# Hybrid decoder layer on eight cores: output weights in other homes, rotations and whole turns from POOL to VectorE

## The chip, the cores and the metric

The kernel runs on all eight NeuronCores of one Trainium2 chip. Each core takes one prompt of 2048 positions and 16 samples of 8 positions, so 2176 rows of width 1024, and the whole set of weights; the cores exchange nothing. The metric is the device time in microseconds of the slowest core. A core has TensorE (PE, with its weight loads as PEld), VectorE (DVE), ScalarE (ACT), GpSimd (POOL) and SyncE (SP), which here only issues transfers.

## The reference

```python
xn   = rms_norm(x, norm_mix)
b_g, c_g, xc, u = split(xn @ w_in)            # 4 x 512 channels
conv = b_g * causal_conv3(c_g * xc)
# S5: 32 groups of 16 channels, 64 complex states each
h_t  = lam_bar * h_{t-1} + b_bar @ u_t
y    = Re(c_mat @ h_t) + d_skip * u
z    = gelu(y);  ssm = z * sigmoid(z @ w_glu + b_glu)
x    = x + concat(conv, ssm) @ w_out
hn   = rms_norm(x, norm_ffn)
x    = x + (silu(hn @ w_gate) * (hn @ w_up)) @ w_down
y    = rms_norm(x, norm_final)
```

The convolution inputs and the states at the end are outputs too.

## The kernel before

Every engine runs a hand-written program; semaphores order them, and each wait names the event it needs. The rows of a core lie in 17 tiles of 128 positions. Matmuls over positions use five chunks of 436 columns (the last has 432). PSUM is eight banks, taken in turn.

*Stages.* Normalise x, transpose it into XT, and project with 16 weight tiles of 128 columns (WIN, six slots, tile numbers m): m=12 to 15 give u (UB), 8 to 11 give xc, 4 to 7 give c, and 0 to 3 give b. Then comes a loop over i = 0 to 3, 128 channels of each part in a pass. On PE a pass is `bm(i-1)` (the b projection), `y_out(i-1)`, four chunks of `cx(i+1)` (xc and c projections), `e_prompt(i+1)` (eight positions of a block folded into its states) and the last chunk of `cx`. After it come `bm(3)`, `e_sample`, `y_out(3)`, the gate matmuls (`glu`), the output projection (`w_out`, 17 tiles, two halves of eight matmuls each; its transposes `tr(1, t)` follow three tiles behind), 22 gate/up blocks and the down projection.

*The scan.* A complex recurrence is made real by a rotation. Its tables are SIN and COS, two buffers each, j%2. ACT writes angles as turns (`angles`), DVE rounds them to whole turns (`turn`, into COS), a subtraction takes the whole turns off (`unturn`, SIN - COS into SIN), and ACT makes cosine and sine from the rest (`sines`). DVE then works through `scan_part(j, hk, 0..4)` for two halves hk: part 0 multiplies the PSUM result by cosine and sine, part 1 adds, part 2 scans (four scans of 256 steps), part 3 multiplies the scan's S1 by the cosine into S2 (event `cm`), and part 4 makes z from S2 and from S3 = S1 * sine. That last product is `back(j, hk)` on POOL (event RTP); part 4 waits for it:

```python
e.wait_ge(*LV(("cm", j, hk)))
e.wait_ge(*RTP((j, hk)))
```

Among these parts DVE's program has `vx` (c * xc out of PSUM; it frees the bank that `cx` wants), `mix` (b * convolution) and `taps` (the convolution, whose end `bm` waits for). DVE's order is written out, and so is ACT's.

*POOL* has `unturn`, `back`, some table work at the start (the memsets of KT and CH, casts into CH), and the queue of cast transfers: WIN, WGLU, WOUT, gate/up and down weights. Its queue is one list: WIN loads 10 to 15 stand between the `back`s, WGLU behind the last `back`, and the eight WOUT loads behind `e_sample` (event ES), as WOUT's homes lie on BLT, which `e_sample` reads.

*SP* loads x, later again as the residual tiles X2 (eight slots): two after the rotations of j=2, two after those of j=3, four after the last sample result, and one more for each tile that is done. PE waits for all eight WOUT tiles before `w_out(0)`; DVE adds X2 to the projection and waits for each tile.

Of the kernel before, what the change touches and what calls it, by code (L numbers as in the profile page):

```python
# [10 lines left out]
BF16 = mybir.dt.bfloat16  # L11
# [5 lines left out]
D = 1024  # L17
# [6 lines left out]
NCP = 256  # L24
# [56 lines left out]
def program(counts, known):  # L81
# [22 lines left out]
    with ExitStack() as st, nc.allow_non_contiguous_dma(reason="small param layouts"):  # L104
# [6 lines left out]
        def sig(name):  # L111
            return Sig(st.enter_context(nc.semaphore("s_" + name)), counts.setdefault(name, {}), known)
# [4 lines left out]
        BLT = T("BLT", 87040, [128, 4, 8, 2, 128], BF16)  # L117
        WOUT = [T("WOUT%d" % k, 87040 + k * 2048, [128, D], BF16) for k in range(8)]
        VX = [T("VX%d" % i, 103424 + i * 10880, [128, 10, NC_]) for i in range(2)]
        XR = [T("XR%d" % i, o, [128, D]) for i, o in enumerate((103424, 107520, 111616, 115712, 174848, 178944))]  # L120
        X2 = [T("X2_%d" % i, 133888 + i * 4096, [128, D]) for i in range(4)]
        X2 += [T("X2_%d" % (4 + i), 103424 + i * 4096, [128, D]) for i in range(4)]
        XN = [T("XN%d" % i, o, [128, D], BF16) for i, o in enumerate((119808, 121856, 158944, 192384))]
# [96 lines left out]

        PP, CHP, RTP = (sig(n) for n in ("pp", "chp", "rtp"))
        BK = Banks()
# [30 lines left out]
        def tensor(e):  # L253
# [211 lines left out]
            for q in range(5):  # L465
                glu(q)
            e.wait_ge(*LDWO(7))
            for t in range(NTILE):
# [16 lines left out]
        def scalar(e):  # L485
# [44 lines left out]
            def angles(j):  # L530
                e.wait_ge(*PV("clr" if j == 0 else "cli"))
                if j >= 2:
                    e.wait_ge(*LV(("cm", j - 2, 1)))
                    e.wait_ge(*RTP((j - 2, 1)))
                for k in range(4):
                    pr = 4 * j + k
                    e.activation(out=SIN[j % 2][:, k, :], in_=IOTA, func=AF.Copy, scale=F8[:, pr:pr + 1]).then_inc(
                        TBA.sem, TBA.up(("a", j, k)))

            def sines(j):  # L540
                c, s = t3(COS[j % 2]), t3(SIN[j % 2])
                e.wait_ge(*PP(("turn", j)))
                e.activation(out=c, in_=s, func=AF.Abs).then_inc(TBA.sem, TBA.up(("abs", j)))
                e.wait_ge(*TBA(("abs", j)))
                e.activation(out=c, in_=c, func=AF.Sin, scale=-TWO_PI, bias=HPI).then_inc(TBA.sem, TBA.up(("cos", j)))
                e.activation(out=s, in_=s, func=AF.Sin, scale=TWO_PI).then_inc(TBA.sem, TBA.up(("sin", j)))
# [189 lines left out]
        def vector(e):  # L736
# [63 lines left out]
            def turn(j):  # L800
                e.wait_ge(*TBA(("a", j, 3)))
                e.tensor_scalar(out=t3(COS[j % 2]), in0=t3(SIN[j % 2]), scalar1=MAGIC, scalar2=MAGIC, op0=ADD,
                                op1=SUB).then_inc(TBV.sem, TBV.up(("r", j)))

            def vx(j, q):
                lo, hi = CH5[q]
                b = BK.of["pj", 4 + j, q]
                e.wait_ge(*PJ((4 + j, q)))
                e.wait_ge(*XCA((j, q)))
                if j == 1 and q == 0:  # L810
                    e.wait_ge(*TR((0, 16, 1)))
                if j >= 2 and q == 0:
                    e.wait_ge(*HAL(("o", j - 2)))
                e.tensor_tensor(out=flat(VX[j % 2])[:, 2 * NC_ + lo:2 * NC_ + hi], in0=PSUM[:, b, 0:hi - lo],  # L814
                                in1=XC[(5 * j + q) % 2][:, 0:hi - lo], op=MUL).then_inc(VXV.sem, VXV.up((j, q)))
# [19 lines left out]
            def scan_part(j, hk, part):  # L835
# [27 lines left out]
                if part == 3:  # L863
                    e.wait_ge(*LV(("sc", j, hk)))
                    e.tensor_tensor(out=f4(S2), in0=f4(S1), in1=cb, op=MUL).then_inc(LV.sem, LV.up(("cm", j, hk)))  # L865
                if part == 4:
                    e.wait_ge(*LV(("cm", j, hk)))
                    e.wait_ge(*RTP((j, hk)))
                    if hk == 0:
# [65 lines left out]
            tt(f4(CLR), f4(CLR), f4(CLP), SUB, "clr", "clr0")  # L935
            turn(0)
            e.wait_ge(*PP("clq"))
            tt(f4(CLI), f4(CLI), f4(CLQ), ADD, "cli", "cli0")
            turn(1)
            for q in range(5):  # L940
                vx(0, q)
# [6 lines left out]
            for i in range(4):  # L948
# [15 lines left out]
                if i == 3:  # L964
                    taps(3, 1)
                    taps(3, 0)
                scan_part(i, 0, 4)
                scan_part(i, 1, 0)
                scan_part(i, 1, 1)
# [65 lines left out]
            for f in range(NF):  # L1035
                for q in range(5):
                    lo, hi = CH5[q]
                    b = BK.of["gu", f, q, 1]
                    if f == 15 and q == 0:
                        for u in range(12, 16):  # L1040
                            e.wait_ge(*STX[u % 8](u))
# [20 lines left out]
        def gpsimd(e):  # L1062
# [15 lines left out]

            def unturn(j):
                e.wait_ge(*TBV(("r", j)))  # L1080
                e.tensor_tensor(out=t3(SIN[j % 2]), in0=t3(SIN[j % 2]), in1=t3(COS[j % 2]), op=SUB).then_inc(
                    PP.sem, PP.up(("turn", j)))

            def back(j, hk):
                sn = SIN[j % 2][:, 2 * hk:2 * hk + 2, :].unsqueeze(1).to_broadcast([128, 2, 2, NCP])
                e.wait_ge(*LV(("sc", j, hk)))
                e.tensor_tensor(out=f4(S3), in0=f4(S1), in1=sn, op=MUL).then_inc(RTP.sem, RTP.up((j, hk)))  # L1087

# [34 lines left out]
            e.tensor_tensor(out=f4(CLQ), in0=c4(O_CI), in1=l4(L9R), op=MUL).then_inc(PP.sem, PP.up("clq"))  # L1123
            unturn(0)
            for n in range(6, 10):
# [9 lines left out]
            for e_ in range(2):  # L1135
# [6 lines left out]
                e.wait_ge(*CHP("last" if e_ else (1, e_)))  # L1142
            unturn(1)
            for i in range(4):
                back(i, 0)
                if 0 < i < 3:
                    unturn(i + 1)
                for n in ((10, 11), (12, 13, 14), (15,), ())[i]:
                    load_win(n)
                back(i, 1)  # L1150
            e.wait_ge(*PJ((11, 4)))
            e.wait_ge(*PJ((7, 4)))
            for k in range(4):
                e.dma_start(out=WGLU[:, k, :], in_=wglu_d[k]).then_inc(LDGLU.sem, LDGLU.up(k, 16))
            e.wait_ge(*ES("es"))
            for k in range(8):
                e.dma_start(out=WOUT[k][:, :], in_=wout_d[k]).then_inc(LDWO.sem, LDWO.up(k, 16))
            e.wait_ge(*YP((3, 7)))
# [7 lines left out]
            e.wait_ge(*XNV((1, 16)))  # L1166
            for t in (9, 10, 11, 16):
                e.wait_ge(*STX[t % 8](t))
# [6 lines left out]
        def sync(e):  # L1175
# [20 lines left out]
            for t in range(4, NTILE):  # L1196
# [4 lines left out]
                LDCC.sem, LDCC.up(0, 16))  # L1201
            e.wait_ge(*LV(("cm", 2, 1)))
            e.wait_ge(*RTP((2, 1)))
            load_x2(0)
            load_x2(1)
            e.wait_ge(*LV(("cm", 3, 1)))
            e.wait_ge(*RTP((3, 1)))
            load_x2(2)
            load_x2(3)
            e.wait_ge(*MXV((3, 4)))  # L1210
# [8 lines left out]
            e.dma_start(out=G2B[:, :], in_=g2_d.partition_broadcast(128)).then_inc(LDG2.sem, LDG2.up(0, 16))  # L1219
            for t in range(4, 8):  # L1220
                load_x2(t)
# [114 lines left out]
```

## Time and profile before

| | |
|---|---|
| time, median of 3 runs | 843.32 us (842.7 to 843.86) |
| the profiled execution | 844.2 us, span 842.7 us on core 0 |
| spans of the cores | 837.8 to 842.7 us |
| PE, DVE, ACT, POOL busy | 760.4, 374.7, 257.0, 114.7 us |
| the chain that ended last, by engine | PE 78%, DVE 9%, issue 5%, DMA 4% |
| of the chain, the transfer of WOUT | 3% |

The chain is followed backwards from the last instruction, at each step to what released it. Busy time is summed over the whole span, which has stages with different limits, so a share alone doesn't say which engine sets the time in a stage. A row of a timeline gives the start, the length, the engine, the line of the kernel, and in brackets how long the engine had stood still before it and what ended that.

### The profile page before, as it was taken

Reading aid. Unit: us, or ns where it says so; the run is one execution under the profiler, and the core shown is the slowest. Engines: PE = TensorE matmul, PEld = TensorE weight load, DVE = VectorE, ACT = ScalarE, POOL = GpSimd, SP = SyncE. Lnnn points to the kernel's source line nnn. Section 1 sums busy time; section 2 is a strip of 40 time slices with the busy share of each in tenths; the row PEclk is TensorE's granted clock in tenths of the full one; section 3 lists DMA queues with packets and bytes.
Section 4 is the critical chain, followed back from the end, with each engine's and each line's share of the span. In section 5 each row is a group of like instructions: output and inputs, shape, how many; then the busy total and the mean of one; then the engine's idle time right before and its main releaser. Section 6 shows DMA issues by size and latency. Waiting matters only on the chain.

```text
span 842.7 us, 13103 instructions; the slowest of 8 cores (837.8 to 842.7 us)
## 1 busy us (share of the span) xinstructions
PE 760.4 (90%) x4876; PEld 394.6 (47%) x4876; DVE 374.7 (44%) x524; ACT 257.0 (30%) x486; POOL 114.7 (14%) x113
## 2 busy tenths in 40 slices
PE   0279986999887999899999999999999999999996
PEld 0136543555443355455555555555555444444442
DVE  3995368999973488522222222222222213323232
ACT  5467642445316344411111111111111111111211
POOL 4640562313140000001010100001010000000000
PEclk9989998999989899999999999999999999999998
DMA  8840211102049386624232232423221042342221
GB/s 212 220 142 2 33 19 26 29 12 61 4 95 225 118 289 216 163 38 75 39 62 52 43 71 38 76 38 65 48 48 29 1 150 100 118 132 101 100 77 74
DMA packets 24253, 72.50 MB, mean 86 GB/s; under 512 B 2944, under 2 KB 3840, under 8 KB 24192
## 3 DMA queue, kind: packets, MB, share of 16 engines
q0 software_dynamic: 10368, 24.12, 17.3%
q1 hardware_dynamic: 13536, 47.38, 16.9%
q8 instruction: 41, 0.67, 0.3%
q10 hardware_dynamic: 288, 0.17, 0.1%
q14 instruction: 20, 0.16, 0.1%
HBM read 77.60 MB, written 18.17 MB: 114 GB/s over the span
## 4 chain that ended last, share of the span: by engine, by line
PE 78%; DVE 9%; issue 5%; DMA 4%; ACT 1%; POOL 1%; DVEq 0%; ACTq 0%; POOLq 0%
PE PSUM L419 39%; PE PSUM L433 19%; PE PSUM L288 8%; PE PSUM L404 7%; DMA WOUT<-wout 3%; DVE XN L782 1%; PE PSUM L268 1%; DVE S L860 1%; DMA PARA<-para 1%; PE PSUM L343 1%; PE PSUM L310 1%; DVE S L848 1%; DVE S L865 1%; DVE CA L831 1%; PE PSUM L375 1%
## 5 line engine op out<-in xcount | busy, mean ns | idle before, releaser
L419 PE MATMUL PSUM<-XT,WGU 128*128 128x436 bf16 (+1 forms) x1760 | 325.6, 348 | 2.4 <-ACT SIL L723 2.4
L419 PEld LDWEIGHTS PSUM<-XT,WGU 128*128 128x128 bf16 x1760 | 172.3, 98 | 154.8 <-issue 4.5
L1044 DVE TENSOR_TENSOR ACT<-PSUM,SIL 128x436 bf16<-128x436 f32 (+1 forms) x110 | 67.1, 611 | 254.7 <-PE PSUM L419 252.8
L433 PE MATMUL PSUM<-WD,ACT 128*128 128x512 bf16 x748 | 161.6, 379 | 1.0 <-DVE ACT L1044 1.0
L288 PE MATMUL PSUM<-XT,WIN 128*128 128x436 bf16 (+1 forms) x640 | 126.1, 357 | 14.9 <-DVE VX L814 7.6
L723 ACT ACTIVATE SIL<-PSUM 128x436 f32<-128x436 f32 (+1 forms) x110 | 58.6, 534 | 260.7 <-PE PSUM L419 260.7
L433 PEld LDWEIGHTS PSUM<-WD,ACT 128*128 128x128 bf16 x748 | 73.1, 98 | 89.5 <-issue 1.4
L288 PEld LDWEIGHTS PSUM<-XT,WIN 128*128 128x128 bf16 x640 | 62.7, 100 | 75.4 <-issue 25.9
L404 PE MATMUL PSUM<-WOUT,MIX 128*128 128x512 bf16 x272 | 63.9, 392 | 7.6 <-DMA WOUT<-wout 7.6
L268 PE MATMUL PSUM<-IDB,XN 128*128 128x128 bf16 x272 | 23.4, 239 | 42.3 <-DVE XN L782 41.6
L1054 DVE TENSOR_TENSOR X1R<-PSUM,X1R 128x512 f32<-128x512 f32 x34 | 23.5, 692 | 84.5 <-PE PSUM L433 84.5
L487 ACT ACTIVATE JNK<-X1R 128x1024 bf16<-128x1024 f32 x17 | 18.0, 1058 | 138.4 <-DVE X1R L1054 138.4
L1073 POOL DMA_DIRECT2D WGU<-wgu x22 | 11.7, 531 | 348.8 <-PE PSUM L419 260.2
L404 PEld LDWEIGHTS PSUM<-WOUT,MIX 128*128 128x128 bf16 x272 | 26.7, 100 | 38.9 <-issue 11.8
L268 PEld LDWEIGHTS PSUM<-IDB,XN 128*128 128x128 bf16 x272 | 19.4, 107 | 48.4 <-issue 44.4
L782 DVE SCALAR_TENSOR_TENSOR XN<-XR,RS,G1B 128x1024 bf16<-128x1024 f32 x17 | 34.4, 2073 | 1.2 <-DVE RS L772 1.1
L1026 DVE TENSOR_TENSOR X<-PSUM,X 128x512 f32<-128x512 f32 x34 | 23.4, 688 | 22.7 <-PE PSUM L404 22.7
L1087 POOL TENSOR_TENSOR S<-S,SIN 128x1024 f32<-128x1024 f32 x8 | 19.9, 2485 | 89.9 <-DVE S L860 89.9
L487 ACT ACTIVATE XN<-X 128x1024 bf16<-128x1024 f32 x17 | 18.0, 1058 | 43.3 <-DVE X L1026 41.4
L504 ACT CAST XT<-PSUM 128x512 bf16<-128x512 f32 x43 | 23.6, 603 | 13.1 <-PE PSUM L268 13.0
L375 PE MATMUL PSUM<-UB,KT 128*128 128x272 bf16 x144 | 22.8, 286 | 2.6 <-DVE ZPO L879 2.0
L1059 DVE SCALAR_TENSOR_TENSOR YO<-X1R,RS,G3B 128x1024 f32<-128x1024 f32 x17 | 21.8, 1285 | 2.7 <-DVE RS L772 2.4
(131 smaller groups left out, 546.5 us busy)
## 6 DMA issues: line engine op xcount, KB each, us to landing
WGU<-wgu POOLq DMA_DIRECT2D x22, 512.0 KB, 5.1
XR<-x SPq DMA_DIRECT2D x17, 512.0 KB, 5.7
X<-x SPq DMA_DIRECT2D x17, 512.0 KB, 5.3
x_s<-X SPq DMA_DIRECT2D x17, 512.0 KB, 3.5
X1R<-x_s SPq DMA_DIRECT2D x17, 512.0 KB, 4.3
y<-YO SPq DMA_DIRECT2D x17, 512.0 KB, 2.9
WD<-wd POOLq DMA_DIRECT2D x22, 256.0 KB, 5.9
WIN<-win POOLq DMA_DIRECT2D x16, 256.0 KB, 6.9
```

What stands on the lines that cost most here:

```text
L268: mm = e.matmul(PSUM[:, b, kk * 128:(kk + 1) * 128], lhsT=XN[i][:, k * 128:(k + 1) * 128], rhs=IDB[:, :], start=True, stop=True)
L288: mm = e.matmul(PSUM[:, b, 0:hi - lo], lhsT=WIN[i][:, k, :], rhs=XT[:, k, lo:hi], start=(k == 0), stop=(k == 7))
L375: e.matmul(PSUM[:, b, 0:NC_], lhsT=KT[:, j, tau, :], rhs=UB[j][:, (s - tau) * NC_:(s - tau + 1) * NC_], start=(tau == 0), stop=False, skip ...
L404: mm = e.matmul(PSUM[:, b, :], lhsT=MIX[k][:, t * 128:(t + 1) * 128], rhs=WOUT[k][:, half * 512:(half + 1) * 512], start=(k == 0), stop=(k ...
L419: mm = e.matmul(PSUM[:, b, 0:hi - lo], lhsT=WGU[f % 3][:, gi, k, :], rhs=XT[:, k, lo:hi], start=(k == 0), stop=(k == 7))
L433: mm = e.matmul(PSUM[:, b, :], lhsT=ACT_[f][:, t * 128:(t + 1) * 128], rhs=WD[f][:, half * 512:(half + 1) * 512], start=(f == 0), stop=(f ...
L487: e.activation(out=junk, in_=x, func=AF.Square, accum_out=SS[ci][:, t:t + 1]).then_inc(SQ.sem, SQ.up((ci, t)))
L504: e.copy(out=XT[:, hh * 4:hh * 4 + 4, t * 128:(t + 1) * 128], in_=PSUM[:, b, :].rearrange("p (k c) -> p k c", k=4)).then_inc(XTA.sem, XTA. ...
L723: e.activation(out=SIL[n % 2][:, 0:hi - lo], in_=PSUM[:, b, 0:hi - lo], func=AF.Silu).then_inc(SLA.sem, SLA.up((f, q)))
L782: e.scalar_tensor_tensor(out=XN[u % 4][:, :], in0=XR[u % 6][:, :], scalar=RS[0][:, u:u + 1], in1=G1B[:, :], op0=MUL, op1=MUL).then_inc(XNV ...
L1044: e.tensor_tensor(out=ACT_[f][:, lo:hi], in0=PSUM[:, b, 0:hi - lo], in1=SIL[(5 * f + q) % 2][:, 0:hi - lo], op=MUL).then_inc(ACV.sem, ACV. ...
L1054: e.tensor_tensor(out=xs, in0=PSUM[:, b, :], in1=xs, op=ADD).then_inc(Y1V.sem, Y1V.up((t, half)))
```

## The change

WOUT's eight tiles get homes that come free earlier: tiles 0 to 3 on COS0 and SIN0, 4, 5 and 6 on WIN slots 4, 5 and 2, tile 7 on the end of VX0. X2 takes COS1, SIN1, BLT and the place of CA3. All four `unturn` and all eight `back` (now event `sm`) move to DVE, and the waits follow. POOL's queue is written anew, with WOUT and WGLU between the passes. SP loads two X2 tiles after the last rotation and six after the last sample result.

```diff
-        WOUT = [T("WOUT%d" % k, 87040 + k * 2048, [128, D], BF16) for k in range(8)]
+        WOUT = [T("WOUT%d" % k, o, [128, D], BF16) for k, o in enumerate(
+            (133888, 135936, 137984, 140032, 162560 + 4 * 2048, 162560 + 5 * 2048, 162560 + 2 * 2048, 112128))]
-        X2 = [T("X2_%d" % i, 133888 + i * 4096, [128, D]) for i in range(4)]
-        X2 += [T("X2_%d" % (4 + i), 103424 + i * 4096, [128, D]) for i in range(4)]
+        X2 = [T("X2_%d" % i, o, [128, D]) for i, o in enumerate(
+            (142080, 146176, 87040, 91136, 95232, 99328, 103424, 107520))]
...
             def angles(j):
                 if j >= 2:
-                    e.wait_ge(*LV(("cm", j - 2, 1)))
-                    e.wait_ge(*RTP((j - 2, 1)))
+                    e.wait_ge(*LV(("sm", j - 2, 1)))
...
             def sines(j):
-                e.wait_ge(*PP(("turn", j)))
+                e.wait_ge(*TBV(("t", j)))
...
         def vector(e):
+            def unturn(j):
+                e.wait_ge(*TBV(("r", j)))
+                e.tensor_tensor(out=t3(SIN[j % 2]), in0=t3(SIN[j % 2]), in1=t3(COS[j % 2]), op=SUB).then_inc(
+                    TBV.sem, TBV.up(("t", j)))
...
                 if part == 3:
                     e.wait_ge(*LV(("sc", j, hk)))
                     e.tensor_tensor(out=f4(S2), in0=f4(S1), in1=cb, op=MUL).then_inc(LV.sem, LV.up(("cm", j, hk)))
+                    e.tensor_tensor(out=f4(S3), in0=f4(S1), in1=sn, op=MUL).then_inc(LV.sem, LV.up(("sm", j, hk)))
                 if part == 4:
-                    e.wait_ge(*LV(("cm", j, hk)))
-                    e.wait_ge(*RTP((j, hk)))
+                    e.wait_ge(*LV(("sm", j, hk)))
...
             turn(0)
+            unturn(0)
...
             turn(1)
+            unturn(1)
...
                 scan_part(i, 0, 4)
+                if 0 < i < 3:
+                    unturn(i + 1)
                 scan_part(i, 1, 0)
...
-                    if f == 15 and q == 0:
-                        for u in range(12, 16):
+                    if f == 12 and q == 0:
+                        for u in range(10, 16):
                             e.wait_ge(*STX[u % 8](u))
...
         def gpsimd(e):
-            unturn(0)
...
-            unturn(1)
             for i in range(4):
-                back(i, 0)
-                if 0 < i < 3:
-                    unturn(i + 1)
                 for n in ((10, 11), (12, 13, 14), (15,), ())[i]:
                     load_win(n)
-                back(i, 1)
-            e.wait_ge(*PJ((11, 4)))
-            e.wait_ge(*PJ((7, 4)))
-            for k in range(4):
-                e.dma_start(out=WGLU[:, k, :], in_=wglu_d[k]).then_inc(LDGLU.sem, LDGLU.up(k, 16))
-            e.wait_ge(*ES("es"))
-            for k in range(8):
-                e.dma_start(out=WOUT[k][:, :], in_=wout_d[k]).then_inc(LDWO.sem, LDWO.up(k, 16))
+                if i == 3:
+                    e.wait_ge(*PJ((2, 4)))
+                    load_wout(6)
+                    e.wait_ge(*PJ((11, 4)))
+                    e.wait_ge(*PJ((7, 4)))
+                    for k in range(4):
+                        e.dma_start(out=WGLU[:, k, :], in_=wglu_d[k]).then_inc(LDGLU.sem, LDGLU.up(k, 16))
+                if i == 2:
+                    e.wait_ge(*PJ((6, 4)))
+                    load_wout(4)
+                    e.wait_ge(*PJ((1, 4)))
+                    load_wout(5)
+                    e.wait_ge(*LV(("sm", 2, 1)))
+                    for k in range(4):
+                        load_wout(k)
+                    e.wait_ge(*HAL(("o", 2)))
+                    e.wait_ge(*TPV((2, 0)))
+                    load_wout(7)
             e.wait_ge(*YP((3, 7)))
             load_gu(0)
...
         def sync(e):
-            e.wait_ge(*LV(("cm", 2, 1)))
-            e.wait_ge(*RTP((2, 1)))
+            e.wait_ge(*LV(("sm", 3, 1)))
             load_x2(0)
             load_x2(1)
-            e.wait_ge(*LV(("cm", 3, 1)))
-            e.wait_ge(*RTP((3, 1)))
-            load_x2(2)
-            load_x2(3)
...
-            for t in range(4, 8):
+            for t in range(2, 8):
                 load_x2(t)
```

PE's wait before `w_out` names the eighth load in the new order (tile 6), and POOL's wait ahead of the first down weights names the stores of tiles 9 and 16 instead of 9, 10, 11 and 16.

## Rows read from the trace of the kernel before

**Rows 1.** The chain that ended last: start us, length us, what.
```profile
246.59 28.79 DMA WOUT<-wout
...
293.04 3.45 PE PSUM L404 x16
```

**Rows 2.** Stretches of core 0: length, busy us by engine, PEclk, DMA share, GB/s.
```profile
147.00:180.00 33.00, 32.02 (x284) 16.96 (x284) 32.90 (x40) 15.73 (x28) 9.00 (x6) 1.00 0.15 26
...
253.00:268.20 15.20, 15.16 (x89) 7.79 (x88) 5.28 (x16) 12.99 (x21) 0.54 (x1) 1.00 1.02 224
268.20:275.70 7.50, 0.00 (x0) 0.00 (x1) 1.27 (x4) 0.63 (x2) 0.00 (x0) 0.71 1.02 225
275.70:292.60 16.90, 16.87 (x68) 7.17 (x69) 7.37 (x11) 5.62 (x10) 0.00 (x0) 0.83 0.26 99
```

**Rows 3.** Timeline of PE, core 0, 105 to 292 us.
```profile
109.00 7.50 PE L288 MATMUL PSUM<-XT,WIN 128*128 128x436 bf16 x40 [1.83 <-DVE VX L814]
...
134.83 6.24 PE L288 MATMUL PSUM<-XT,WIN 128*128 128x436 bf16 x24 [5.73 <-DVE VX L814]
...
147.62 7.51 PE L288 MATMUL PSUM<-XT,WIN 128*128 128x436 bf16 x40 [1.66 <-DVE CA L831]
...
180.49 7.51 PE L288 MATMUL PSUM<-XT,WIN 128*128 128x436 bf16 x40 [0.81 <-DVE CA L831]
...
230.33 7.51 PE L288 MATMUL PSUM<-XT,WIN 128*128 128x436 bf16 x40 [1.07 <-DVE CA L831]
...
244.16 0.39 PE L375 MATMUL PSUM<-UB,KT 128*128 128x272 bf16 x1 [1.97 <-DVE ZPO L879]
...
275.73 16.86 PE L404 MATMUL PSUM<-WOUT,MIX 128*128 128x512 bf16 x64 [7.57 <-DMA WOUT<-wout]
```

**Rows 4.** Timeline of DVE, core 0, 98 to 182 us.
```profile
125.46 1.22 DVE L865 TENSOR_TENSOR S<-S,COS 128x1024 f32<-128x1024 f32 x1
129.07 0.69 DVE L876 TENSOR_TENSOR Z<-S,S 128x510 bf16<-128x510 f32 x1 [2.39 <-POOL S L1087]
...
147.70 1.21 DVE L845 TENSOR_TENSOR S<-PSUM,COS 128x1024 f32<-128x1024 f32 x1
148.83 1.21 DVE L848 TENSOR_TENSOR S<-PSUM,SIN 128x1024 f32<-128x1024 f32 x1
...
156.59 2.65 DVE L865 TENSOR_TENSOR S<-S,COS 128x1024 f32<-128x1024 f32 x1
...
160.37 2.31 DVE L879 TENSOR_TENSOR ZPO<-S,S 128x2 f32<-128x2 f32 x1
...
170.30 3.18 DVE L865 TENSOR_TENSOR S<-S,COS 128x1024 f32<-128x1024 f32 x1
```

**Rows 5.** Timeline of POOL, core 0, 98 to 182 us.
```profile
159.99 2.66 POOL L1081 TENSOR_TENSOR SIN<-SIN,COS 128x1024 f32<-128x1024 f32 x1 [1.83 <-DVE COS L802]
...
170.03 2.37 POOL L1087 TENSOR_TENSOR S<-S,SIN 128x1024 f32<-128x1024 f32 x1 [5.76 <-DVE S L860]
```

**Rows 6.** Timeline of ACT, core 0, 85 to 290 us.
```profile
98.75 1.06 ACT L543 ACTIVATE COS<-SIN 128x1024 f32<-128x1024 f32 x1 [1.33 <-POOL SIN L1081]
```

**Rows 7.** Timeline of DVE, core 0, 19 to 110 us.
```profile
32.17 2.48 DVE L740 TENSOR_TENSOR PB<-L9R,bbr 128x2048 f32<-128x2048 f32 x1
...
104.99 3.36 DVE L802 TENSOR_SCALAR COS<-SIN 128x1024 f32<-128x1024 f32 x1 [8.53 <-ACT SIN L537]
```

**Rows 8.** Timeline of POOL, core 0, 0 to 110 us.
```profile
32.67 2.24 POOL L1118 TENSOR_SCALAR NBDI<-bbi 64x256 f32<-64x256 f32 x1 [0.17 <-POOL BDR L1116]
...
35.60 1.45 POOL L1118 TENSOR_SCALAR NBDI<-bbi 64x256 f32<-64x256 f32 x1 [0.16 <-POOL BDR L1116]
...
104.23 3.56 POOL L1131 MEMSET CH<- 128x4096 f32 x1
```

**Rows 9.** Spans of the cores.
```profile
core 6: 840.4 us, clock 0.981
```

**Rows 10.** Timeline of PE, core 6, 265 to 300 us.
```profile
273.93 16.55 PE L404 MATMUL PSUM<-WOUT,MIX 128*128 128x512 bf16 x64 [5.72 <-DMA WOUT<-wout]
```

More of the change, by code:

```diff
@@ L219, in program @@
                              "acv", "y1v", "yov", "ktv", "tbv"))
-        PP, CHP, RTP = (sig(n) for n in ("pp", "chp", "rtp"))
+        PP, CHP = (sig(n) for n in ("pp", "chp"))
         BK = Banks()
@@ L466, in tensor @@
                 glu(q)
-            e.wait_ge(*LDWO(7))
+            e.wait_ge(*LDWO(6))
             for t in range(NTILE):
@@ L1077, in load_wd, with load_wout @@
                 e.dma_start(out=WD[f][:, :], in_=wd_d[f]).then_inc(LDWD.sem, LDWD.up(f, 16))
[L1079 to L1087, printed above, removed]
+            def load_wout(k):
+                e.dma_start(out=WOUT[k][:, :], in_=wout_d[k]).then_inc(LDWO.sem, LDWO.up(k, 16))
             e.memset(idf, 1.0).then_inc(PP.sem, PP.up("idf"))
@@ L1166, in gpsimd @@
             e.wait_ge(*XNV((1, 16)))
-            for t in (9, 10, 11, 16):
+            for t in (9, 16):
                 e.wait_ge(*STX[t % 8](t))
```

## The prediction

> **What bounds the kernel now.** I read the chain that ended last first: it is TensorE nearly all the way, but one transfer stands in it, the eight tiles of the output weights, and it ends the wait in front of the output projection [rows 1]. Then I cut the span by stage. From 147 to 180 us (one pass of the state-space loop) PE is busy 32.0 of 33 us and VectorE 32.9 of 33: the two are level, and every idle microsecond of PE there is DVE's to give back. From 268.2 to 275.7 both stand still while the DMA engines are full, and the stretch behind it runs at a granted clock of 0.83 [rows 2]. Third, PE's timeline with what ended each wait: `vx` and `taps` on DVE in front of the passes (5.73, 1.66, 0.81, then 1.07 for the last `bm`), the last z on DVE in front of the last `y_out` (1.97), and the weights (7.57) [rows 3]. The reader should see there that the first 64 matmuls behind the weights take 16.86 us, while 16 later ones take 3.45 [rows 1, 3]. Last, DVE and POOL side by side, to see why DVE is so full [rows 4, 5].
>
> **The weights.** Today POOL queues them behind the last sample matmul, as their homes lie on BLT, and eight of them, with WGLU and four x tiles, share full DMA engines at 224 GB/s [rows 2]. The new homes are COS0/SIN0 (free after the `sm` of j=2), slots 4, 5 and 2 of WIN and the tail of VX0. The first gate, the last tile of m=6, opens before the pass at 180.49, the last, that of m=2, before the `bm` at 230.33 [rows 3]; so at least 38 us are left until PE wants the weights at 268.2, and the load of today takes 28.79 with the engines full [rows 1, 2]. The wait of 7.57 us goes whole. What comes due next are the residual tiles X2: two go at the last rotation, six together with G2 after the last sample result, by my estimate near 237 and 244 (the last z now ends just ahead of 244.16 [rows 3]). That is 3.5 MB, with 1 MB for the first gate/up tile, 4.5 MB in all; at 224 GB/s some 20 us, done near 264. `w_out` needs the first two tiles near 267, and each further one 3.5 us later; X2 stays hidden with 10 us to spare for all but the first. Without that cover each late microsecond would stop PE only once eight banks are full, 13.8 us after `w_out` starts. POOL's WIN loads lose their place behind the POOL multiplies and come earlier; no WIN load is waited for in any row of the chain. WGLU moves ahead with them. DVE's wait for stores moves from f=15 to f=12, and twelve of the 22 gate/up blocks still lie between the stores and it: nothing.
>
> **The clock.** Behind the 7.57 us stall the clock is granted at 0.71 and then 0.83 of full, a mix of the levels 1.2 and 2.4 GHz [rows 2]; 64 matmuls at the later pace are 64 x 3.45/16 = 13.80 us, so 3.06 us are lost there [rows 1, 3]. With PE going straight from the gate matmuls, which run at 1.00 in 253 to 268 [rows 2], it should get these back. The Trainium skill, "TensorE: Matmul & The Clock Gate", section "What's actually happening", says the same way round that the half-rate clock is the resting state and that activity lifts it; by it, too, a stall removed is worth more than its length.
>
> **The rotations.** Eight multiplies (`back`) and four subtractions (`unturn`) leave POOL and become DVE instructions of 128x1024. DVE's price for one: the rotation by the cosine at 125.46 takes 1.22, and two in a row start 1.13 apart (147.70, 148.83) [rows 4]. The other cosine rotations take 2.65 and 3.18, and each of these has a POOL multiply over it: POOL at 170.03 runs 2.37, to 172.40, and the rotation that started at 170.30 ends at 173.48, 1.08 after it. At 125.46 DVE came first, took 1.22, and then waited 2.39 for POOL's result at 129.07 [rows 4, 5]. So who comes second waits the whole instruction out. The subtraction does it too: a DVE store of two elements takes 2.31 at 160.37, and ends within 0.03 us of POOL's 159.99 + 2.66 [rows 4, 5]. Without POOL a pair costs 1.13 + 1.22 = 2.35, no more than the single rotation today. Bounds for a moved instruction: 1.13 below, 2.65 above (were the long rotations long by themselves); I take 1.13, as the row at 125.46 is the same instruction, uncovered.
>
> The rule behind it stands in the Trainium skill, "SBUF — State Buffer", section "Who interferes with whom": a VectorE instruction with two SBUF inputs and a GpSimd instruction that reads SBUF shut each other out for a whole instruction; the rows agree, 3.18 against 1.22. By the rule the sum is the one below, and without it the third rival's.
>
> Stage by stage, always on the path that sets the end:
> - Stage 0: the first z waits 2.39 for POOL and starts at 129.07; with `sm` on DVE it starts near 125.46 + 1.13 + 1.22 + 0.1 = 127.9, 1.17 earlier. `vx` behind it, for which PE waits 5.73, moves with it. The second rotation costs 3.1 to 3.2 as at 170.30, so 0.83 more by the time of `taps`. PE is ready at 145.96 - 1.17 = 144.8, `taps` at 145.6: the pass starts 2.0 earlier.
> - Stage 1: DVE gains 0.30 (2.65 - 2.35), about 2.1 - 1.13 = 1.0 on the subtraction and 0.83 (3.18 - 2.35), 2.1 in all; PE can take only its 0.81 of waiting. 0.8.
> - Stage 2: the same pattern, 0.8.
> - Stage 3: no loads of work on PE but `bm` and `y_out`. The two rotations give 0.3 each, and of what DVE gained ahead in stage 2 I take 0.3 (from nothing to 0.4, as its `mix` still waits for `bm`): 0.9, inside the waits of 1.07 and 1.97 [rows 3].
>
> That is 4.5 us. Its floor is 0, its ceiling the 2.0 + 2.1 + 2.1 + 0.9 = 7.1 that DVE frees.
>
> **The two early subtractions.** The first one held ScalarE's sines back by 1.33 us at 98.75 [rows 6]; that goes. The second is the one place where the change could hurt itself. POOL's memsets of KT and CH (3.56 for CH) come about 3.2 us earlier by my estimate, so the one of 104.23, which ended at 107.79, ends near 104.6; today it held the turn of 104.99, which took 3.36 and ended 0.56 after it [rows 7, 8]. The new turn comes at 103.7, is held to 104.6 and ends near 105.2; POOL's cast of CH then starts, and the second `unturn` comes behind it. Do such single-input POOL instructions and DVE shut each other out? At 32.67 one took 2.24 under DVE's multiply of 32.17, against 1.45 at 35.60 [rows 7, 8]. So yes: `unturn` waits out 2 us, and `vx(0,0)` comes at 108.2, as today. Bounds: 0 gained, or the 1.83 PE waits at 109.00 [rows 3]. I take 0.
>
> **Sum.** 2.0 + 0.8 + 0.8 + 0.9 + 7.57 + 3.06 = 15.1 us. The profiled run took 844.2 (span 842.7 and 1.5 around it), so it would become 829.1; the median of the runs is 843.3, 0.9 below it, and becomes **828.2**. On core 6 (span 840.4) the stall is 5.72 and the first 64 matmuls 16.55: 4.5 + 5.7 + 2.75 = 13.0 off 840.4 is 827.4, and core 0's span becomes 827.6: the cores end nearly together, and core 0 still sets the time [rows 9, 10].
>
> **The rivals.**
> 1. The stages give nothing, as PE takes each gain back in another wait. For it: PE is busy 32.0 of 33 us. Against: the waits named are DVE's. 843.3 - 10.6 = 832.7.
> 2. The clock still falls: something short stops PE at the start of `w_out`, the bank release or X2. 828.2 + 3.1 = 831.3. Against: the slack of 10 us above.
> 3. DVE becomes the bound, and the kernel gets slower: a two-input SBUF instruction on DVE costs 2.65 for itself. Ten of the twelve lie on the path after 119 us: 10 x 2.57 - 2.39 = 23.3 more, less 10.6, so 856. It decides from 1.30 us a piece on (10 x 1.30 - 2.39 = 10.6), if POOL's silence gives nothing. For it: DVE is full already. Against: 1.22 at 125.46.
> 4. The second `unturn` is not held, and `vx(0,0)` comes 1.83 earlier: 826.4. For it: the order of the two is set by 0.1 us.
> 5. The change does not bring the weights early: eight loads stand in one POOL queue behind six waits in a fixed order, and one late gate holds the rest. 843.3 - 4.5 = 838.8. Against: every gate opens before 230 [rows 3].
>
> **Chances and range.** Forecast 0.60 (828.2, give or take 1.6), rival 1 0.11, rival 2 0.09, rival 3 0.03, rival 4 0.13, rival 5 0.04. The range runs from rival 4 to rival 2, with 0.6 to 1.2 us for the runs' own spread (842.7 to 843.86) and the terms' bounds: 825.2 to 831.9; outside lie rivals 1, 3 and 5. One measurement tells about 0.2% (1.7 us) from no change. Faster 0.96, same 0.01, slower 0.03.
>
> **What would show it.** Right: no PE wait for WOUT; the first 64 matmuls of `w_out` in 13.8 us at a clock of 1.00; all cosine and sine rotations at 1.1 to 1.2, none at 2.6; no long store of two elements; PE's wait in front of `bm` gone in stages 1 and 2 and about 0.8 left in front of stage 1's pass; `vx(0,0)` still near 108.2. Wrong: a PE wait for DVE's X1 (X2 late) at `w_out`, a rotation over 1.3, a growing PE wait for `taps`, or WOUT still landing near 270.

## The result, and the profile after

The changed kernel takes 830.86 us (median of 4 runs, 829.4 to 831.82) against 843.59 for the kernel before in the same set: a ratio of 0.9851, 95% interval 0.9831 to 0.9871. A second set gave 830.73 (829.94 to 831.39), ratio 0.9842 (0.9828 to 0.9856). The forecast was 828.2 with a range of 825.2 to 831.9: faster by 12.7 us rather than 15.1. All ratios here leave out the few runs that were over 1.5% above the fastest of their kernel.

The profiled execution took 831.82, span 829.9 on core 2. The page, the chain's shares and one of its groups of instructions:

```profile
span 829.9 us, 13087 instructions; the slowest of 8 cores (825.3 to 829.9 us)
PE 758.4 (91%) x4876; PEld 394.5 (48%) x4876; DVE 373.3 (45%) x536; ACT 256.9 (31%) x486; POOL 83.1 (10%) x101
PE 88%; DVE 5%; issue 2%; DMA 2%; ACT 1%; SPq 1%; DVEq 0%; ACTq 0%
L405 PE MATMUL PSUM<-WOUT,MIX 128*128 128x512 bf16 x272 | 61.0, 379 | 0.0
```

The output weights have left the chain [rows 1], and the 272 matmuls of `w_out` have no idle time ahead of them. POOL lost 31.6 us of work, and DVE, which took on twelve instructions, was busy for 373.3 instead of 374.7: what it no longer spends waiting for POOL inside its instructions pays for the new ones.

The stretches of core 0 that answer to [rows 2] (start and end us, length, then busy us of PE, PEld, DVE, ACT and POOL, the granted clock, DMA share, GB/s):

```profile
147.00:180.00 33.00, 32.97 (x292) 17.61 (x291) 32.38 (x45) 15.72 (x28) 1.58 (x3) 1.00 0.20 32
249.20:264.10 14.90, 14.90 (x84) 7.93 (x82) 5.27 (x16) 12.93 (x21) 0.53 (x1) 1.00 0.88 240
264.10:277.80 13.70, 13.60 (x64) 6.21 (x64) 8.63 (x15) 6.29 (x12) 0.00 (x0) 1.00 0.32 118
```

In the pass PE is busy for 32.97 of 33 us, and DVE for 32.38. `w_out` follows the gate matmuls with no gap and at a clock of 1.00, the upper level of 2.4 GHz. The same in PE's timeline of core 0, which answers to [rows 3]:

```profile
109.10 7.50 PE L289 MATMUL PSUM<-XT,WIN 128*128 128x436 bf16 x40 [1.86 <-DVE VX L819]
...
133.85 6.79 PE L289 MATMUL PSUM<-XT,WIN 128*128 128x436 bf16 x24 [4.66 <-DVE VX L819]
145.83 7.51 PE L289 MATMUL PSUM<-XT,WIN 128*128 128x436 bf16 x40 [0.31 <-DVE CA L836]
174.79 10.45 PE L289 MATMUL PSUM<-XT,WIN 128*128 128x432 bf16 x56
...
226.09 7.51 PE L289 MATMUL PSUM<-XT,WIN 128*128 128x436 bf16 x40 [0.80 <-ACT MIX L593]
...
239.10 0.32 PE L327 MATMUL PSUM<-UB,BLT 32*128 32x16 bf16 x21 [2.55 <-issue]
239.59 0.39 PE L376 MATMUL PSUM<-UB,KT 128*128 128x272 bf16 x1 [0.17 <-issue]
...
264.17 13.76 PE L405 MATMUL PSUM<-WOUT,MIX 128*128 128x512 bf16 x62
```

Row by row: the wait at 109 is unchanged (1.86 for 1.83), those of 5.73 and 1.66 are 4.66 and 0.31, and `bm(1)` runs in one row with the chunk before it (174.79, no wait). The last `y_out` is put down to issue here, to PE's own instructions, but on core 0 that says little: it starts 0.37 us behind the end of DVE's last store (239.07 + 0.15), as on core 1, where that store is named as what it waited for (0.36). DVE on core 0, answering to [rows 4]:

```profile
103.61 1.86 DVE L802 TENSOR_SCALAR COS<-SIN 128x1024 f32<-128x1024 f32 x1 [5.67 <-ACT SIN L537]
105.57 2.87 DVE L807 TENSOR_TENSOR SIN<-SIN,COS 128x1024 f32<-128x1024 f32 x1
108.36 1.12 DVE L819 TENSOR_TENSOR VX<-PSUM,XC 128x436 f32<-128x436 f32 x2
...
125.55 1.23 DVE L870 TENSOR_TENSOR S<-S,COS 128x1024 f32<-128x1024 f32 x1
126.69 1.22 DVE L871 TENSOR_TENSOR S<-S,SIN 128x1024 f32<-128x1024 f32 x1
128.09 0.69 DVE L881 TENSOR_TENSOR Z<-S,S 128x510 bf16<-128x510 f32 x1 [0.18 <-DVE S L871]
...
154.81 1.21 DVE L870 TENSOR_TENSOR S<-S,COS 128x1024 f32<-128x1024 f32 x1
...
158.28 0.15 DVE L884 TENSOR_TENSOR ZPO<-S,S 128x2 f32<-128x2 f32 x1
```

All rotations are at 1.2, the store of two elements at 0.15. Only the two early instructions are long, the `turn` at 103.61 (1.86) and the `unturn` at 105.57 (2.87); in the passes they take 0.68 and 1.21.

**Where the gain stands.** One core is not the kernel. The table compares the start of each stage, after against before, in us; the means are over the eight cores, the last one from the profile of the second set, which is another execution of the same changed kernel. The terms are differences between one line and the next.

| | forecast | core 0 | mean of 8 | mean of 8, second set |
|---|---|---|---|---|
| up to the first gate matmul | -4.5 | -4.05 | -4.75 | -5.46 |
| stall before `w_out` | -7.57 | -7.51 | -7.00 | -6.54 |
| first 64 matmuls of `w_out` | -3.06 | -3.11 | -2.19 | -2.18 |
| from there to the down projection | 0 | +0.30 | +1.10 | +0.23 |
| sum | -15.1 | -14.4 | -12.8 | -13.95 |

The spans of the first pair of profiles fell by 14.4 us on core 0 and by 12.2 to 13.3 on the seven others; their mean by 12.8. Which core is the slowest changes from execution to execution. Core 0 was it in the profiled execution of the kernel before, but in only 4 of the 24 others with a span on record for each core, and in none of the 8 of the changed kernel. Over all of these the mean of the eight spans is 839.6 us before and 827.1 after: 12.5 less.

### The profile page after: what moved, and what is told of

Same layout as the page of the kernel before. It is cut to its first block, busy times and chain, and to the rows that moved or that the text cites. A ratio compares the mean times of both kernels' runs of the same rounds, so it can differ in the third digit from the quotient of the medians.

```text
span 829.9 us, 13087 instructions; the slowest of 8 cores (825.3 to 829.9 us)
## 1 busy us (share of the span) xinstructions
PE 758.4 (91%) x4876; PEld 394.5 (48%) x4876; DVE 373.3 (45%) x536; ACT 256.9 (31%) x486; POOL 83.1 (10%) x101
## 4 chain that ended last, share of the span: by engine, by line
PE 88%; DVE 5%; issue 2%; DMA 2%; ACT 1%; SPq 1%; DVEq 0%; ACTq 0%
PE PSUM L420 39%; PE PSUM L434 19%; PE PSUM L289 13%; PE PSUM L405 7%; PE PSUM L376 2%; DMA XR<-x 2%; DVE XN L782 2%; PE PSUM L394 2%; PE PSUM L269 1%; PE PSUM L381 1%; PE PSUM L311 1%; PE PSUM L344 1%; DVE PB L740 1%; SPq L1186 0%; DVE CLR L740 0%
## 5 line engine op out<-in xcount | busy, mean ns | idle before, releaser
L405 PE MATMUL PSUM<-WOUT,MIX 128*128 128x512 bf16 x272 | 61.0, 379 | 0.0
L788 DVE SCALAR_TENSOR_TENSOR XN<-X,RS,G2B 128x1024 bf16<-128x1024 f32 x17 | 21.8, 1284 | 2.1 <-DVE RS L772 0.5
```

The costliest lines, as they stand in the source:

```text
L405: mm = e.matmul(PSUM[:, b, :], lhsT=MIX[k][:, t * 128:(t + 1) * 128], rhs=WOUT[k][:, half * 512:(half + 1) * 512], start=(k == 0), stop=(k ...
```

## The experiments

Each kernel was timed against the kernel before on its own chip. The kernel before took 844.1 to 845.4 us in these sets, so gains are best compared by the ratios, which have 95% intervals; a mark such as "start of the gate matmuls" is a mean over eight cores of the profiled execution.

**The weights alone** (all rotations and subtractions on POOL, shown against the changed kernel):

```diff
+            def back(j, hk):
...
+                e.tensor_tensor(out=f4(S3), in0=f4(S1), in1=sn, op=MUL).then_inc(RTP.sem, RTP.up((j, hk)))
...
             for i in range(4):
+                back(i, 0)
+                if 0 < i < 3:
+                    unturn(i + 1)
...
```

> The new homes of the output weights and of X2 and the early loads, with all back and unturn on POOL as before. Theory of the prediction (weights 7.6 + clock 3.06, rotations 4.5, and the two add): 843.6 - 10.6 = 833.0, PE goes from the gate matmuls into w_out without a wait and the first 64 matmuls take 13.8 us. Rival (the rotations do nothing, all comes from the weights): 830.9, as the whole change.

Measured: 835.42 us, 0.9886 (0.9870 to 0.9902), by the ratio a gain of 9.6 us where 10.6 were expected. The start of the gate matmuls stands at 253.34 against 253.16 before, so the stages gained nothing, and `w_out` follows them at once at full pace. PE on core 0, with the rows for the stages and for `w_out`:

```profile
134.16 6.24 PE L289 MATMUL PSUM<-XT,WIN 128*128 128x436 bf16 x24 [5.73 <-DVE VX L815]
146.95 7.51 PE L289 MATMUL PSUM<-XT,WIN 128*128 128x436 bf16 x40 [1.67 <-DVE CA L832]
...
267.53 13.76 PE L405 MATMUL PSUM<-WOUT,MIX 128*128 128x512 bf16 x62
```

The waits of 5.73 and 1.67 are those of [rows 3]. So the new homes do all of the weights' term (the stall is 6.7 us shorter on the mean core, against 7.0 in the whole change), and the early loads need nothing from the rotations.

**The rotations alone** (homes, WOUT loads and X2 as before; POOL's queue, against the changed kernel):

```diff
...
+            e.wait_ge(*LV(("sc", 3, 1)))
+            e.wait_ge(*PJ((11, 4)))
+            e.wait_ge(*PJ((7, 4)))
+            for k in range(4):
+                e.dma_start(out=WGLU[:, k, :], in_=wglu_d[k]).then_inc(LDGLU.sem, LDGLU.up(k, 16))
+            e.wait_ge(*ES("es"))
+            for k in range(8):
+                load_wout(k)
...
```

> All rotations and subtractions on DVE, the weights and X2 in their old homes and loaded as before. Theory: the passes gain 4.2 to 4.5 us up to the end of bm(3); the weight loads start after the sample matmuls, which gain less (1 to 4 us by core, as their instructions arrive late), and take some 28 us from there, so 840 to 842. Rival (the stages give nothing): 843.6, with bm(3) where it was.

Measured: 837.74 us, 0.9905 (0.9887 to 0.9924): by the ratio a gain of 8.0 us, where 1.6 to 3.6 were expected. The gate matmuls start 4.30 earlier, as the stages' term says (4.5); the rest is that the weights' wait shrank as well. POOL's issues on core 0 in this kernel, then in the kernel before:

```profile
233.76 2.12 POOL L1150 DMA_DIRECT2D WGLU<-wglu  x4 [57.25 <-DVE S L864]
239.83 4.23 POOL L1088 DMA_DIRECT2D WOUT<-wout  x8 [3.96 <-PE PSUM L326]
```
```profile
240.80 2.19 POOL L1154 DMA_DIRECT2D WGLU<-wglu  x4
242.95 4.27 POOL L1157 DMA_DIRECT2D WOUT<-wout  x8
```

With no `back` in POOL's queue WGLU goes out at the last scan, 6 us ahead of WOUT instead of 2, and from issue to landing a WOUT tile takes 14.1 us here against 19.8 before (median of eight, core 0). That WGLU's earlier start is the reason fits these rows; no run moves WGLU alone. From the gate matmuls to `w_out` it is 18.90 against 21.79. The two halves gain 8.3 and 7.8 us by the start of the down projection and together 12.8: they share about 3 us of the weights' wait. The forecast counted them as separate terms; for the whole change that was right, for each half alone it was not.

**The products back on POOL** (only `back`; the subtractions stay on DVE):

```diff
-                    e.tensor_tensor(out=f4(S3), in0=f4(S1), in1=sn, op=MUL).then_inc(LV.sem, LV.up(("sm", j, hk)))
...
+            def back(j, hk):
...
+                e.wait_ge(*LV(("sc", j, hk)))
+                e.tensor_tensor(out=f4(S3), in0=f4(S1), in1=sn, op=MUL).then_inc(RTP.sem, RTP.up((j, hk)))
```

> The changed kernel with all eight back on POOL again, the unturn on DVE. Theory: the first pass loses what it won (1.8 to 2.0), the second and third lose nothing or little (DVE keeps 1.0 of the 0.81 that PE can take), the last one 0.6 to 0.9: 833.3 to 833.8, rotations by the cosine at 2.65 and 3.18 again. Rival (PE bound, nothing moves): 830.9. Rival (each microsecond of DVE counts): 835.4.

Measured: 834.9 us, 0.9882 (0.9864 to 0.9900), which is 833.6 of the 843.6 that the forecast went by, and 3 to 4 us above the changed kernel (by the ratios 0.9882 - 0.9847 = 0.0035, by the start of the down projection 662.4 against 658.5). DVE, then POOL, on core 0:

```profile
124.59 1.23 DVE L871 TENSOR_TENSOR S<-S,COS 128x1024 f32<-128x1024 f32 x1
128.20 0.69 DVE L882 TENSOR_TENSOR Z<-S,S 128x510 bf16<-128x510 f32 x1 [2.39 <-POOL S L1092]
...
136.58 3.16 DVE L871 TENSOR_TENSOR S<-S,COS 128x1024 f32<-128x1024 f32 x1
...
155.72 2.65 DVE L871 TENSOR_TENSOR S<-S,COS 128x1024 f32<-128x1024 f32 x1
```
```profile
124.63 3.39 POOL L1092 TENSOR_TENSOR S<-S,SIN 128x1024 f32<-128x1024 f32 x1 [11.34 <-DVE S L866]
...
136.31 2.34 POOL L1092 TENSOR_TENSOR S<-S,SIN 128x1024 f32<-128x1024 f32 x1 [7.20 <-DVE S L866]
```

All the old figures return with the POOL multiply: 2.39, 3.16, 2.65. At 124.6 DVE came 0.04 first and POOL needed 3.39 instead of 2.34; at 136 POOL came first and DVE needed 3.16 instead of 1.22. The Trainium skill, "SBUF — State Buffer", section "Who interferes with whom", says that a VectorE instruction with two SBUF inputs contends with a GpSimd instruction that reads SBUF, and that the order of issue decides who blocks; these four rows agree.

**The late subtractions back on POOL** (`unturn` of j=2 and 3 only):

```diff
                 scan_part(i, 0, 4)
-                if 0 < i < 3:
-                    unturn(i + 1)
```

> The changed kernel with the third and fourth unturn back on POOL. Theory (in the second and third pass DVE had 1.3 us more than PE could take): DVE loses 1.0 in each of the two passes by the stall of 2.2 at a small store, PE loses nothing or up to 0.2: 830.9 to 831.3. Rival (DVE is what bounds the passes): 832.9.

Measured: 831.0 us, 0.9835 (0.9819 to 0.9850), no different from the changed kernel. A store of two elements waits for POOL again, and little comes of it:

```profile
156.16 0.69 DVE L881 TENSOR_TENSOR Z<-S,S 128x510 bf16<-128x510 f32 x1
156.76 2.33 DVE L884 TENSOR_TENSOR ZPO<-S,S 128x2 f32<-128x2 f32 x1
```

The first pass (from one first `y_out` matmul to the next, mean over the cores) takes 31.90 us instead of 31.89, the second 32.10 instead of 31.81. So of 2 us of DVE some 0.3 reach the time; the rest is free, as PE is busy nearly throughout. But the subtractions are worth something by themselves. In the kernel before the passes took 32.85 and 32.87; with the products back on POOL and the subtractions on DVE they take 32.12 and 32.13. Either move alone gives most of what the two give together.

**Each sine product twice** (the second writes the same values):

```diff
+                    e.wait_ge(*LV(("sm0", j, hk)))
+                    e.tensor_tensor(out=f4(S3), in0=f4(S1), in1=sn, op=MUL).then_inc(LV.sem, LV.up(("sm", j, hk)))
```

> The changed kernel with each of the eight sine rotations done twice on DVE (the second writes the same values). It prices one more 128x1024 product with two SBUF inputs on the path. Theory (1.1 to 1.2 us a piece, DVE without slack ahead of z in stage 0 and 3, half hidden in stages 1 and 2): all rotations stay at 1.1 to 1.25, eight of them add 9 us of DVE time, time 836 to 840. Rival A (DVE is off the path now): 831. Rival B (2.65 a piece, the price under which the change would have been slower): near 850.

Measured: 839.52 us, 0.9951 (0.9934 to 0.9969), 8.7 above the changed kernel, 1.09 for each of the eight on average. DVE, then PE, on core 0:

```profile
125.32 1.22 DVE L871 TENSOR_TENSOR S<-S,SIN 128x1024 f32<-128x1024 f32 x1
126.65 1.22 DVE L873 TENSOR_TENSOR S<-S,SIN 128x1024 f32<-128x1024 f32 x1
128.04 0.69 DVE L883 TENSOR_TENSOR Z<-S,S 128x510 bf16<-128x510 f32 x1 [0.17 <-DVE S L873]
```
```profile
147.12 9.06 PE L289 MATMUL PSUM<-XT,WIN 128*128 128x436 bf16 x40 [2.33 <-DVE CA L836]
```

The first of these and its double stay at 1.22, behind a cosine product of 1.23: the prediction's third rival (2.65 for itself) is excluded by its own rows. The first pass grows from 31.89 to 33.30, by 1.4 for 2.3 of DVE work, so DVE had only some 0.9 us of slack in a pass. The eight do not cost alike, then, and the clock enters too: on four cores the 40 matmuls behind the longer wait take 9.1 us instead of 7.51, as in the PE row. A second set of eight costs 8.7 us; the first set was still worth moving, as back on POOL it costs 3 to 4 more.

**The cast waits for the early subtraction** (POOL's casts into CH wait for `unturn(1)`):

```diff
             e.wait_ge(*PP("ch0"))
             e.wait_ge(*PV("cli"))
+            e.wait_ge(*TBV(("t", 1)))
```

> One wait more: POOL's casts of CH start only after the second unturn on DVE. Theory (that unturn is held by the first cast: it took 2.87 instead of 1.23): unturn ends about 1.7 us earlier, vx(0,0) too, PE's wait of 1.86 ahead of the third chunk of cx(0) goes, 829.1 us against 830.9. Rival (PE takes it back in the waits of 1.20 for KT, 1.65 for xc and 4.66 for vx behind it): 830.9.

Measured: 829.5 us, 0.9829 (0.9815 to 0.9844), the changed kernel in the same set 830.73: 1.2 less, with intervals that overlap (the mean of the eight spans, over four executions each, is 825.7 against 827.0). The mechanism shows plainly; DVE, POOL and PE of core 0, a row of each:

```profile
105.95 1.22 DVE L807 TENSOR_TENSOR SIN<-SIN,COS 128x1024 f32<-128x1024 f32 x1
```
```profile
107.31 1.88 POOL L1140 CAST CH<-CLR 64x2048 bf16<-64x2048 f32 x1 [2.01 <-DVE SIN L807]
```
```profile
107.84 7.50 PE L289 MATMUL PSUM<-XT,WIN 128*128 128x436 bf16 x40 [0.22 <-DVE VX L819]
```

The subtraction takes 1.22 instead of 2.87, and PE waits 0.22 instead of 1.86. From the first state matmul to the first `y_out` it is 53.74 us instead of 55.36 (means over the cores).

**The sample matmuls in two halves inside the last `bm`**, so that their instructions are on hand earlier:

```diff
-            bm(3)
-            e_sample()
...
+            for q in range(5):
+                proj(four, 3, q, MXV, (3, q))
+                if q == 2:
+                    e_sample((0, 1))
+                if q == 4:
+                    e_sample((2, 3))
```

> The 256 sample matmuls are split: half behind the third chunk of bm(3), half behind the fifth. Theory (PE uses up its instructions faster than they arrive, so the last 21 come 2.3 to 3.9 us late; with slow matmuls between the halves they arrive in time): the sample matmuls end before DVE's last z, y_out(3) starts 0.2 us after z on every core, that is up to 1.9 us earlier on the slowest core, about 829.5 us. Rival (the instructions come when the transfers of that time let them, wherever PE is): the last ones start as late as now, 830.9.

Measured: 831.82 us, 0.9857 (0.9841 to 0.9874), the changed kernel in the same set 830.73: the theory failed. Granted clock and PE of core 0, then a row of core 1:

```profile
231.00:234.00 3.00, 3.00 (x10) 1.30 (x10) 1.72 (x4) 0.00 (x0) 0.00 (x0) 0.54 0.02 5
```
```profile
230.91 4.79 PE L289 MATMUL PSUM<-XT,WIN 128*128 128x436 bf16 x16
235.63 1.17 PE L328 MATMUL PSUM<-UB,BLT 32*128 32x16 bf16 x128
238.88 0.39 PE L378 MATMUL PSUM<-UB,KT 128*128 128x272 bf16 x1 [2.08 <-DVE ZPO L891]
```
```profile
232.66 3.10 PE L289 MATMUL PSUM<-XT,WIN 128*128 128x436 bf16 x16
```

The second half did come in time (128 in one row, 1.17 us); in the first half the last four are late (by 1.15 on core 0). On core 0 PE goes on behind them at a clock of 0.54, and sixteen wide matmuls take 4.79 instead of 3.10; so it is on five of the eight cores, while cores 1, 2 and 5 keep full pace. But `y_out(3)` is later on those three as well: it starts 142.4 to 142.7 us behind the first state matmul, in the changed kernel of the same set 141.8 on the mean, and on every core DVE's z ends the wait for it (1.73 to 2.80). So the clock is a part of the loss and not the whole. That the sample matmuls and their gap, put between the chunks of `bm`, hold back DVE's `mix` and with it z fits the rows, but no run here separates it. Both edits together (cast and halves):

> The cast that waits and the split sample matmuls together. If both theories hold they add, as they lie in different stretches: 827.7 us. If the first is taken back further on, as the third.

Measured: 830.15 us, 0.9837 (0.9823 to 0.9850), against 827.7 expected. One gain less one loss.

**X2 later** (the first two X2 tiles behind the last sample result):

```diff
             e.wait_ge(*LV(("sm", 3, 1)))
-            load_x2(0)
-            load_x2(1)
...
```

> The changed kernel with the first two X2 loads behind the last sample result instead of behind the last rotation. On core 2 the last 21 sample matmuls wait 3.92 us for their own instructions while X2 tiles 0 and 1 fill the DMA engines. Theory: the X2 transfers delay the fetching of these instructions; without them the gap is 2.8 us or less on all cores, last y_out starts about 1 us earlier on core 2, time about 830 (or unchanged where another core sets it). Rival: the gap is set by the number of instructions, stays at 2.3 to 3.9, time 830.8. A third way: X2 comes late for w_out's first additions, and w_out stalls: over 832.

Measured: 830.56 us, 0.9842 (0.9825 to 0.9859), no change. The last 21 sample matmuls wait 2.28 to 2.55 us on the eight cores, in the changed kernel's first profile 2.28 to 3.92. PE on core 2, changed kernel first, then X2 later:

```profile
241.58 0.32 PE L327 MATMUL PSUM<-UB,BLT 32*128 32x16 bf16 x21 [3.92 <-issue]
```
```profile
237.65 0.33 PE L327 MATMUL PSUM<-UB,BLT 32*128 32x16 bf16 x21 [2.55 <-issue]
```

This does not show that X2 was to blame: in the changed kernel's second profile, with X2 in its place, the gap is 2.02 to 2.55. The 3.92 was one execution's. Nor does X2's place cost anything that these times can tell.

**SiLU early.** The one place where cores lost in the profile of the change is the gate/up block. Behind a wait of 2.44 us for ScalarE, which loads a table between the last transposes and the first SiLU, 1728 matmuls took 317.8 us on five cores of the kernel before and about 319.4 on three, and take 319.5 on all eight in this profile. In the second profile of the same kernel they take 317.8 on four cores and 319.3 to 319.5 on four. PE on core 1 of before and the stretch there, the same of core 2 of after, then core 2 in the second profile:

```profile
351.08 317.81 PE L419 MATMUL PSUM<-XT,WGU 128*128 128x436 bf16 x1728 [2.44 <-ACT SIL L723]
```
```profile
351.10:355.10 4.00, 4.00 (x22) 2.12 (x23) 1.74 (x3) 0.79 (x2) 0.00 (x0) 1.00 0.57 101
```
```profile
340.64 319.50 PE L420 MATMUL PSUM<-XT,WGU 128*128 128x436 bf16 x1728 [2.44 <-ACT SIL L723]
```
```profile
340.60:344.60 4.00, 3.96 (x13) 1.78 (x14) 1.13 (x2) 0.85 (x2) 0.00 (x0) 0.57 0.84 155
```
```profile
338.98 317.81 PE L420 MATMUL PSUM<-XT,WGU 128*128 128x436 bf16 x1728 [2.45 <-ACT SIL L723]
```

The wait is the same, the clock behind it is 1.00 or 0.57, by core and by execution. The edit lets ScalarE do the first two SiLU chunks ahead of its last transpose copy:

```diff
             xts(1, 14)
             xts(1, 15)
+            silu(0, 0)
+            silu(0, 1)
             xts(1, 16)
             for f in range(NF):
-                for q in range(5):
+                for q in range(2 if f == 0 else 0, 5):
                     silu(f, q)
```

> The changed kernel with one edit: ScalarE runs the first two SiLU chunks ahead of the last transpose copy, in its idle 2.81 us, so that the table load of 1.28 us no longer stands between that copy and the bank that TensorE waits 2.44 us for. Theory (the clock behind this short wait fell on all eight cores, and it cost 1.69 us beside the wait itself): the wait is gone, the 1728 gate/up matmuls take 317.8 us on every core instead of 319.5, the time falls by 3 to 4 us from 830.8 to about 827. Rival A (the clock falls for another reason, here the change of stage from transposes to gate/up matmuls): the wait goes, the block stays at 319.5, about 828.4. Rival B (the DVE product takes the place of the wait as the bank's last user): 830.8.

Measured: 826.89 us (826.5 to 827.26), 0.9800 (0.9783 to 0.9817). PE on core 2 (no wait ahead of the 1728 matmuls), then ScalarE:

```profile
334.96 317.97 PE L420 MATMUL PSUM<-XT,WGU 128*128 128x436 bf16 x1728
```
```profile
332.20 1.28 ACT L723 ACT_TABLE_LOAD   x1
333.50 0.96 ACT L723 ACTIVATE SIL<-PSUM 128x436 f32<-128x436 f32 x2
```

The wait and the slow start are both gone, on all eight cores (318.0 on each): 2.44 + 1.53 = 3.97 us for a core that had paid both, and the time is 3.97 lower. Rival A (the change of stage lowers the clock) falls: the block starts at full pace where nothing stands ahead of it, and so it does on the eight cores of the next kernel.

**SiLU early, and the cast waits** (both edits as above):

> The early SiLU chunks together with the cast waits of x2. Theory: the two are in stages far apart and add: 4 us (if the clock comes back) and 1.2 us, so about 825.6. Rival: only the bare wait comes back, about 827.2; or the sum is lost in the last y_out, about 827.

Measured: 824.93 us, 0.9775 (0.9755 to 0.9795). The two add up within 0.7 us of the expectation. This is the fastest version here, 6 us below the changed kernel.

## Why the prediction was nearly right

*The weights: right.* No PE wait for WOUT; -7.51 on core 0 for 7.57. X2, the next thing due, stayed hidden: `w_out` has no wait for it. The weights-only kernel shows that the homes alone do it, and rival 5 (a late gate in POOL's queue) falls.

*The clock: right on core 0.* The first 64 matmuls run at 1.00, 3.11 us won for 3.06 forecast. Rival 2 falls, though by the time alone its 831.3 came nearer to the 830.86 than the forecast: on all eight cores these matmuls take 13.6 to 13.8 us.

*The rotations: right, with the mechanism shown both ways.* 1.13 was taken for a moved product; two now start 1.14 apart (125.55, 126.69), and 1.22 is the row. That the doubled ones cost 1.09 each agrees in part by chance, as that is an average of dearer and half hidden ones. Stage 0 gave 1.8 on core 0 (147.62 to 145.83, [rows 3]) for 2.0, a pass 0.97 for 0.8, the stages 4.05 to 5.46 for 4.5, by core 0 and by the two means. Counted from each core's first state matmul to the last `y_out`, so that the stages ahead do not enter, it is 4.6 (146.4 to 141.8 on most cores). Two details were off. The wait in front of stage 1's pass is 0.31 on core 0, where the 24 matmuls ahead of it took 6.79 us instead of 6.24; it is 0.83 to 0.97 on five other cores, for 0.8 forecast. And of the late subtractions' 1.0 us a stage little reaches the time once the products have moved, as the prediction's limit (PE's 0.81 of waiting) implied. Rivals 1 and 3 fall, the first by the rotations-only kernel, the third by the doubled products.

*The early subtraction: right.* It is held for 2.87 us by the cast, `vx(0,0)` comes at 108.36 for 108.2 forecast, and the order is as it was reasoned. The rows that it was reasoned from were weak: POOL's instruction of 32.67 ends 0.26 behind DVE's (32.67 + 2.24 against 32.17 + 2.48), too soon for its 1.45 to have been shut out whole. The kernel with the cast that waits shows what those rows did not. Rival 4 would have needed the edit of the cast waits, which gives about 1.2 us of its 1.83.

*The step that was mis-sized: "the cores end nearly together, and core 0 still sets the time".* The prediction read the stall and the clock from the core that lost most to the two in that execution (39.15 us from its gate matmuls to the end of the first 64 of `w_out`; the least was 35.65), and checked one other core for those terms only. Core 0 did gain 14.4. But it was not the slowest core of the kernel, only of that execution, and the sum of 15.1 holds for it alone. Seven cores gained 12.2 to 13.3: on the mean core the stall was worth 7.00 and the slow start 2.19, and over all executions on record the mean span fell by 12.5.

The gate/up block took back 1.10 more in the first pair of profiles, a term that was in no part of the working, but only 0.23 in the second. Three of eight cores before and all eight after paid for the wait of 2.44 with a lower clock, then four of eight in the second profile of the same kernel. So this is a spread between executions and not shown to be an effect of the change. Why a core pays at one time and not at another is open; the runs show only that none pays where the wait is gone (318.0 on all 16 cores of two kernels). That the time fell within the range is in part luck: the range reached that far for rival 2 (831.3), which was wrong.

Last, core 2 rather than core 0 ended last in the profiled run: it came to the first state matmul 1.0 us after core 0 (98.86 against 97.84), and its last `y_out` waited for sample matmuls that came at 241.58, where z was there at 240.3.

## What to carry to other kernels

Read every term of a sum on all cores, and in more than one execution: the slowest core of an execution is the one whose terms happened to be large, and another one sets the time in the next. A stall is worth its length and, on the cores where the clock falls, the slow start behind it; the best edit here (4 us for moving two SiLU chunks) took away a wait of 2.4 us in a stage that nobody had touched. A product belongs on the engine that would wait for it anyway if the two engines shut each other out of SBUF, even if that engine is the full one.

## What the runs showed of the hardware that was not expected

- PE waits where the profile names no releaser. Of the 256 sample matmuls, each 16 columns wide, the last 21 wait 2.0 to 3.9 us, put down to issue, in every kernel that runs them together. That their instructions come too late is the likely reading, not a shown one. In the first profile of the changed kernel they set the last `y_out` on cores 2 and 5, where it starts 1.73 and 0.64 us behind z's last store instead of 0.36 to 0.37; in the second profile on none.
- In the two kernels with halves the clock fell behind the first 128 sample matmuls on 7 of 16 cores (sixteen wide matmuls in 4.79 us) and held on 9 (3.10 to 3.11). PE had stood still there for 1.15 to 1.71 us on all but one core; that one (core 1 of the kernel with both edits) had no gap and held. Whether the small matmuls or the gap lower the clock is not shown.
- The same 2.44 us wait costs 0 or about 1.6 us of clock behind it, by core and by execution. The Trainium skill, "ScalarE: Activation LUTs", section "What ACT_TABLE_LOAD costs", gives a load of about 1.28 us and a drain of about as much again for a change of tables. The trace agrees on the load (1.28); the first SiLU starts 0.02 us behind it (332.20 + 1.28 to 333.50), so no drain shows between the two.
